# A hybrid decoder layer on eight cores: two places for raw weights alone, some MLP units in pieces, and another order for the projections and for two units' splits

## The chip, the cores and the metric

The kernel runs on one Trainium2 chip, on all 8 of its cores. Every core runs the same program on its own 128 rows of the sequence (and on the rows before them that its attention looks at); the cores don't talk to each other. The metric is the device time in microseconds of the slowest core.

## The reference

One layer, causal, in float32, for 1024 tokens of width 1024. Cut to what matters:

```python
def mixer(xn, ...):
    proj = xn @ w_in                      # u, gv, q, k, v of 512 columns each
    u, gv = gelu(u), gelu(gv)
    a_out = head_rms(u * (w_spatial_masked @ rms_norm(gv) + b))     # per chunk of 128
    sb = stick_breaking_attention(q, k, v)                          # 8 heads of 64
    return (concat(a_out, head_rms(sb)) * head_norm_g) @ w_out
h = x + mixer(rms_norm(x, g0), ...)
h = h + cross_attention(rms_norm(h, g1), rms_norm(mem, g2), w_cq, w_ckv, w_co)   # 4 heads, 256 memory rows
h = h + relu(rms_norm(h, g3) @ w_ff1) ** 2 @ w_ff2                  # hidden 4096
y = rms_norm(h, norm_final_g)
```

## The kernel before, in words

**Products in three parts.** Each operand of a large product is split into a high part, rounded to float32r by ScalarE (`split_hi`, the rows of L313 and L314), and a low part, raw minus high, by VectorE (`split_lo` and L349). TensorE then runs three matmuls for one: high by high, high by low, low by high (`three`, L1124 to L1127).

**Weights in units.** A unit is 4 x 128 rows by 512 columns of a weight matrix: 1 MB, and 12 matmuls of 512 columns. There are 62 (L47 has the first number of each matrix; the MLP's 32 begin at `U_FF` = 30). `PLACE` (L53 to L56) gives each unit one of ten places of 16 KB per partition. SP loads the raw weights into the half of a place that later holds the low part (`W_RAW` and `W_LO` have one address, L143 to L145), so a load has to wait until the unit before in that place was used (`freed`, L356 to L369; `load_unit`, L375 to L396). ScalarE splits after the landing (`weight_hi`, L333 to L339), VectorE after ScalarE (`weight_lo`, L346 to L349), TensorE waits for the low part (`wait_unit`). `pieces` (L67 to L69) says in how many pieces a unit is split: four for the first two units, two up to `U_FF + 3`, one for the rest.

**The order is written out by hand**, once for each engine, and every engine works through its list in order; semaphores hold it to the others. SP issues its loads in the order of their numbers, so a load that waits holds all later ones.

- Projections. TensorE: keys for all heads, then `token_group` calls of 24 matmuls each: V0 to V3, Q, the transposes of Q (`turn`, L1131; after ScalarE's copy `q_scaled`, L562), V4, U, V5, GV, two `logits`, V6, `logits(2)`, V7, the transposes of the spatial weights. ScalarE (L559 to L576) and VectorE (L878 to L888) follow with the splits of Q, of the units for U, of V4, of the second unit for GV, the gelu of U, V5, the two units `U_K2` and `U_K2 + 1`, the gelu of GV. ScalarE then makes the sigmoids of heads 0 and 1 (L585, L591), the values of V6, the split of the memory (8 parts), its squares and the values of V7; `turn_a(0)` waits for those.
- Head loop (8 heads): `turn_a(h)` waits for GpSimd's product of head h (`weigh`, L469), which waits for VectorE's scan (`scan`, L893) and ScalarE's two sigmoids. Beside each head stands one eighth of the memory keys (`mem_keys`) or the spatial product. `mem_keys(4)` reads unit `U_K2 + 3` (two pieces): ScalarE splits one piece behind head 3 and one behind head 4, VectorE its low pieces behind a_T of head 4 (before `scan(6)`) and of head 5 (before `scan(7)`), L965 to L966.
- Then `W_out`, the memory values, the cross attention with `U_CQ` to `U_CQ + 3`, `W_co`, and the MLP: eight groups of 512 hidden columns, each two units of W1 (`expand`) and two of W2 (`shrink`), with `hidden(g)` (relu and square), a transpose and its split in between. ScalarE's list at the start of the MLP is (L797 to L801):

```python
            hidden(0)
            weights_hi(act, ff1_unit(2, 0))
            hidden(1)
            weights_hi(act, ff1_unit(2, 1))
            hidden_hi(0)
```

- Tail: VectorE adds each half of the last sum to h (L1113) and multiplies by the gain (L1115), ScalarE squares it, GpSimd makes the scale (three operations for the two halves, two of them after the second), then VectorE and ScalarE write one half of y each, and SP stores both (L431 to L433).

SBUF is full: W_CQ's second half and the MLP's first units have places whose users before them finish late. The final gain `GF` (one row repeated to all 128 partitions, 0.5 MB) is loaded between `U_FF + 3` and `U_FF + 4`.

Of the kernel before, what the change touches and what calls it, by code (L numbers as in the profile page):

```python
# [16 lines left out]
F32 = mybir.dt.float32  # L17
# [40 lines left out]

def ff1_unit(g, half):
    return U_FF + g + 2 * half if g < 2 else U_FF + 4 + 4 * (g - 2) + half  # L60
# [6 lines left out]
def pieces(u):  # L67

    return 4 if u < U_V else 2 if u < U_FF + 4 else 1  # L69
# [24 lines left out]
def loads_of_place(u):  # L94

    return sum(PLACE[v] == PLACE[u] for v in range(U_V, u + 1))
# [3 lines left out]
TOKEN_GROUPS = ("V0", "V1", "V2", "V3", "Q", "V4", "U", "V5", "GV", "V6", "V7")  # L100
# [24 lines left out]
def build(nc, first, x_later, x_rows, x_own, mem_t, mem_rows, weights, small, w_spatial, v_gain, final_gain, y):  # L125
# [26 lines left out]

    KT = at("keys_T", [P, HEADS // 2, 2, SEQ], F32R, 128)
# [80 lines left out]
    HSUM = [stat(2) for _ in range(3)]  # L234
    HR = [stat(1) for _ in range(3)]
    HR_SQ = stat(1)
# [15 lines left out]
    unit_in = {p: sem(f"unit_in_{p}") for p in HI_KB}  # L252
    w_hi, w_lo, w_used = (sem("w_" + n) for n in ("hi", "lo", "used"))
# [24 lines left out]
    class Rows:  # L278
# [13 lines left out]
        sem(n) for n in ("ff1_done", "hidden_scale", "ff_relu", "ff_sq", "hid_turned", "hid_hi", "hid_lo", "ff2_used"))  # L292
    y_gained, y1_made, y0_made, y_out = (sem("y_" + n) for n in ("gained", "1_made", "0_made", "out"))
# [8 lines left out]
    quarts = (slice(0, QUART), slice(QUART, HALF))  # L302

# [21 lines left out]
    def raw_piece(u, j):  # L325

        return FIRST[:, 4 * u + j:4 * u + j + 1, 1, :] if u < U_V else piece(W_RAW, u, j)
# [5 lines left out]
    def weight_hi(act, u, j):  # L333
# [3 lines left out]
        else:  # L337
            act.wait_ge(unit_in[PLACE[u]], 16 * loads_of_place(u))
# [31 lines left out]

    block = nc.Block()
    with block:

        @block.sync
        def _(sp):  # L375
            def load_unit(u):
                before = unit_before(u)
# [1209 lines left out]
```

## Time and profile before

| | |
|---|---|
| median of 2 runs | 350.03 us (349.23 to 350.84) |
| the profiled execution | 351.58 us |
| its span, first to last instruction, slowest core (2) | 349.1 us |
| spans of the 8 cores | 341.2 to 349.1 us |
| busy on core 2 | TensorE 332.1, weight loads 284.0, VectorE 256.0, ScalarE 237.0, GpSimd 33.3 us |
| DMA on core 2 | 77.90 MB, 223 GB/s on average |

The time is that of the slowest core, and the span is what the trace shows of it; the rest lies ahead of the first and behind the last instruction. Each core has its own landings and its own granted clock. In the rows, L numbers are lines of the kernel before, a row of the timeline is: start, length, engine, line, operation, tiles out<-in, shape, count, and in brackets the engine's idle time just before with what ended it.

### The profile page before, as it was taken

How to read it: one execution, taken by the hardware profiler on the slowest of the kernel's cores; microseconds unless marked ns; L12 is line 12 of the kernel's file. 1: busy time of each engine (PE TensorE's matmuls, PEld its weight loads, DVE VectorE, ACT ScalarE, POOL GpSimd, SP SyncE). 2: the span in 40 equal slices, each digit the busy share in tenths (PEclk: the TensorE clock that was granted, in tenths of full speed). 3: DMA queues.
4: the chain of work that ended last, by engine and by line, in shares of the span. 5: the costliest groups of instructions: out<-in, count | busy, mean ns of one | idle time of the engine just before them, and what ended most of it. 6: DMA issues, size and time to landing. Idle time of an engine off the chain costs nothing.

```text
span 349.1 us, 4542 instructions; the slowest of 8 cores (341.2 to 349.1 us)
## 1 busy us (share of the span) xinstructions
PE 332.1 (95%) x1774; PEld 284.0 (81%) x1774; DVE 256.0 (73%) x289; ACT 237.0 (68%) x324; POOL 33.3 (10%) x40
## 2 busy tenths in 40 slices
PE   7999999998899999979998999999979999999992
PEld 6888888886688899979987888997758888888771
DVE  1666208996946988798747888879849978787883
ACT  3768735848757867575626588687779778677852
POOL 1000020000000642425010010000220000000001
PEclk9999999999999999996999999999998999999998
DMA  7999817409684320783069969759999999999911
GB/s 184 311 325 326 299 42 202 121 0 241 211 254 138 100 83 0 223 222 100 1 200 329 308 185 309 310 161 275 279 337 332 341 335 335 339 332 353 378 44 60
DMA packets 12404, 77.90 MB, mean 223 GB/s; under 512 B 1504, under 2 KB 1504, under 8 KB 3936
## 3 DMA queue, kind: packets, MB, share of 16 engines
q1 hardware_dynamic: 12240, 77.60, 69.7%
q8 instruction: 14, 0.23, 0.3%
q10 hardware_dynamic: 144, 0.02, 0.1%
q14 instruction: 6, 0.05, 0.1%
HBM read 77.09 MB, written 0.52 MB: 222 GB/s over the span
## 4 chain that ended last, share of the span: by engine, by line
PE 72%; DVE 14%; DMA 6%; ACT 4%; issue 2%; POOLq 0%; POOL 0%; DVEq 0%; ACTq 0%
PE ps L1125 21%; PE ps L1126 20%; PE ps L1127 20%; DVE w_lo L349 6%; DMA w_raw<-weights 5%; PE ps L1131 4%; DVE keys_T L318 3%; PE ps L1261 3%; DVE keys_scaled L847 1%; ACT w_hi L313 1%; DMA gains_and_bias<-small 1%; PE ps L1201 1%; DVE q_T_lo L318 1%; PE ps L1202 1%; DVE a_T L318 1%
## 5 line engine op out<-in xcount | busy, mean ns | idle before, releaser
L349 DVE TENSOR_TENSOR w_lo<-w_raw,w_hi 128x1024 fp32r<-128x1024 f32 (+1 forms) x88 | 136.1, 1576 | 31.0 <-ACT w_hi L313 30.9
L313 ACT ACTIVATE w_hi<-w_raw 128x1024 fp32r<-128x1024 f32 (+1 forms) x88 | 113.9, 1332 | 25.6 <-DMA w_raw<-weights 25.4
L1125 PE MATMUL ps<-w_hi,h_T 128*128 128x512 f32 x80 | 32.9, 412 | 2.7 <-DVE w_lo L349 2.2
L1125 PE MATMUL ps<-w_hi,xT_hi 128*128 128x512 f32 x80 | 31.6, 395 | 1.2 <-DVE w_lo L349 1.2
L1126 PE MATMUL ps<-w_lo,h_T 128*128 128x512 f32 x80 | 31.9, 398 | 0.0
L1127 PE MATMUL ps<-w_hi,h_T 128*128 128x512 f32 x80 | 31.8, 397 | 0.0
L1127 PE MATMUL ps<-w_hi,xT_lo 128*128 128x512 f32 x80 | 31.2, 390 | 0.0
L1126 PE MATMUL ps<-w_lo,xT_hi 128*128 128x512 f32 x80 | 31.1, 389 | 0.0
L1125 PE MATMUL ps<-w_hi,ff_hidden_T 128*128 128x512 f32 x64 | 25.3, 395 | 0.1
L1127 PE MATMUL ps<-w_hi,ff_hidden_T 128*128 128x512 f32 x64 | 24.9, 389 | 0.0
L1126 PE MATMUL ps<-w_lo,ff_hidden_T 128*128 128x512 f32 x64 | 24.9, 389 | 0.0
L1127 PE MATMUL ps<-xT_hi,w_lo 128*128 128x512 f32 x60 | 23.4, 390 | 0.0
L1126 PE MATMUL ps<-xT_lo,w_hi 128*128 128x512 f32 x60 | 23.4, 389 | 0.0
L1125 PE MATMUL ps<-xT_hi,w_hi 128*128 128x512 f32 x60 | 23.3, 389 | 0.0
L1125 PE MATMUL ps<-memT_hi,w_hi 128*128 128x256 f32 x64 | 19.4, 304 | 1.9 <-DVE w_lo L349 1.9
L1125 PEld LDWEIGHTS ps<-w_hi,h_T 128*128 128x128 f32 x80 | 15.4, 192 | 6.4 <-issue 2.6
L893 DVE TENSOR_TENSOR_SCAN one_minus_beta<-one_minus_beta 128x1024 f32<-128x1024 f32 x8 | 18.2, 2283 | 2.4 <-ACT one_minus_beta L585 2.2
L313 ACT ACTIVATE keys_T<-keys_scaled 64x512 fp32r<-64x512 f32 x16 | 10.1, 630 | 13.4 <-DVE keys_scaled L847 13.2
L469 POOL TENSOR_TENSOR beta<-beta,one_minus_beta 128x1023 f32<-128x1023 f32 x8 | 16.5, 2066 | 24.3 <-DVE one_minus_beta L893 24.3
L1125 PEld LDWEIGHTS ps<-w_hi,xT_hi 128*128 128x128 f32 x80 | 15.0, 188 | 4.6 <-issue 1.6
L1126 PE MATMUL ps<-memT_lo,w_hi 128*128 128x256 f32 x64 | 18.7, 293 | 0.0
L1127 PE MATMUL ps<-memT_hi,w_lo 128*128 128x256 f32 x64 | 18.7, 292 | 0.0
(212 smaller groups left out, 729.0 us busy)
## 6 DMA issues: line engine op xcount, KB each, us to landing
w_raw<-weights SPq DMA_DIRECT2D x58, 1024.0 KB, 12.2
x_rows<-x_rows SPq DMA_DIRECT2D x4, 1024.0 KB, 20.6
x_and_key_weights<-first SPq DMA_DIRECT2D x7, 512.0 KB, 11.6
x_later<-x_later SPq DMA_DIRECT2D x4, 512.0 KB, 17.3
w_raw_A<-weights SPq DMA_DIRECT2D x1, 1024.0 KB, 6.0
w_raw_B<-weights SPq DMA_DIRECT2D x1, 1024.0 KB, 11.4
memT<-mem_t SPq DMA_DIRECT2D x1, 1024.0 KB, 5.8
mem_rows<-mem_rows SPq DMA_DIRECT2D x1, 1024.0 KB, 7.6
```

Of the source, the lines that this page charges most:

```text
L313: return nc.scalar.activation(out, src, ACT.Copy)
L318: return nc.vector.tensor_tensor(out, src, f32(hi), ALU.subtract)
L349: dve.tensor_tensor(piece(W_LO, u, j), raw_piece(u, j), f32(piece(W_HI, u, j)), ALU.subtract).then_inc(w_lo, 1)
L469: pool.tensor_tensor(BETA[h % 3][:, 0:SEQ - 1], BETA[h % 3][:, 0:SEQ - 1], M[h % 2][:, 1:SEQ], ALU.mult).then_inc(weighed, 1)
L847: nc.vector.tensor_tensor(KS[:, i % 2, :], PS[:, i, :] if half else K_RAW[:, i, :], R[:, halves[half]], ALU.mult).then_inc(k_scaled, 1)
L893: nc.vector.tensor_tensor_scan(m, m, m, 1.0, ALU.mult, ALU.bypass).then_inc(scanned, 1)
L1125: mm(out, s_hi, m_hi, start=first, stop=False)
L1126: mm(out, s_hi, m_lo, start=False, stop=False)
L1127: return mm(out, s_lo, m_hi, start=False, stop=last)
L1131: last = nc.tensor.transpose(PS[:, bank, tok(q)], chunk(k), ident[:, :])
L1201: mm(out, Q_HI[:, odd, f, :], KT[:, f, odd, halves[half]], start=True, stop=False)
L1261: last = mm(PS[:, 2, tok(h % 4)], A_T[h % 2][:, part, tok(tb)], V[:, tb, h, :], start=tb == 0 and part == 0, stop=tb == TB - 1 and part == 1)
```

## The change

**Two places for raw weights alone.** `W_AHEAD[0]` at 76 KB and `W_AHEAD[1]` at 120 KB (8 KB a partition each). Units `U_CQ + 2` and `U_FF` are loaded into the first, `U_CQ + 3` and `U_FF + 1` into the second (`STAGE`); their split parts go to their old places, and the wait for these places moves from SP to ScalarE (`place_free`). `U_CQ + 2` is loaded after the last GpSimd product, ahead of `U_V2[1]`, `U_CQ + 3` in its turn, `U_FF` when `U_CQ + 2` has been split. `O2`, `H2_T` and `JUNK` move to other addresses. `GF` is loaded after unit `U_FF + 11`.

**Pieces.** Units `U_FF + 4` to `U_FF + 7` are split in two pieces. ScalarE splits the first of them before `hidden(0)`, and the second's pieces before and after `hidden(1)`'s place.

**Orders.** V5 and V4 go ahead of U on TensorE, with Q's transposes between V4 and V5; ScalarE and VectorE split V4 before U's units and V5 before GV's second. Both pieces of `U_K2 + 3` are split behind head 4.

**The end.** The last unit's product is computed in two parts of 256 columns in banks 3 and 5; the sum of the other seven groups for these columns is added to h before. Three squares with their own sums, a scaled sum on VectorE, and ScalarE stores its half of y itself.

```diff
+STAGE = {U_CQ + 2: 0, U_CQ + 3: 1, U_FF: 0, U_FF + 1: 1}
...
-    return 4 if u < U_V else 2 if u < U_FF + 4 else 1
+    return 4 if u < U_V else 2 if u < U_FF + 8 else 1
...
-TOKEN_GROUPS = ("V0", "V1", "V2", "V3", "Q", "V4", "U", "V5", "GV", "V6", "V7")
+TOKEN_GROUPS = ("V0", "V1", "V2", "V3", "Q", "V4", "V5", "U", "GV", "V6", "V7")
...
+    W_AHEAD = [at(f"w_ahead{i}", [P, 4, HALF], F32, kb) for i, kb in enumerate((76, 120))]
...
-    O2 = at("cross_out", [P, D], F32, 120)
+    O2 = at("cross_out", [P, D], F32, 72)
...
-    H2_T = at("h2_T", [P, 2, KC, P], F32R, 76)
-    JUNK = at("squares_unused", [P, 2, HALF], F32, 100)
+    H2_T = at("h2_T", [P, 2, KC, P], F32R, 96)
+    JUNK = at("squares_unused", [P, 2, HALF], F32, 104)
...
@@ weight_hi
-            act.wait_ge(unit_in[PLACE[u]], 16 * loads_of_place(u))
+            if u in STAGE:
+
+                act.wait_ge(ahead_in[STAGE[u]], 16 * loads_of_stage(u))
+                place_free(act, u)
+            else:
+                act.wait_ge(unit_in[PLACE[u]], 16 * loads_of_place(u))
@@ load_unit
+                if u in STAGE:
+                    if u == U_CQ + 2:
+
+                        sp.wait_ge(weighed, HEADS)
+                    elif u == U_CQ + 3:
+
+                        sp.wait_ge(w_used, used_count(U_OUT_A + 1))
+                        sp.wait_ge(o_summed, 2)
+                    else:
+
+                        sp.wait_ge(w_lo, piece_count(u - U_FF + U_CQ + 2, pieces(u) - 1))
+                    sp.dma_start(W_AHEAD[STAGE[u]][:, :, :], unit_of(u)).then_inc(ahead_in[STAGE[u]], 16)
+                    return
@@ sync
             for u in range(U_K2 + 2, U_FF + 4):
-                load_unit(u)
+                if u != U_CQ + 2:
+                    load_unit(u)
                 if u == U_OUT_A + 1:
 
                     sp.dma_start(H[:, :], x_own).then_inc(own_in, 16)
-
-            sp.wait_ge(*freed(U_V2[3]))
-            sp.dma_start(GF[:, :], final_gain.to_broadcast([P, D])).then_inc(gf_in, 16)
+                    load_unit(U_CQ + 2)
+
             for u in range(U_FF + 4, N_UNITS):
                 load_unit(u)
+                if u == U_FF + 11:
+
+                    sp.dma_start(GF[:, :], final_gain.to_broadcast([P, D])).then_inc(gf_in, 16)
@@ scalar, projections
+            values_hi(4)
             weights_hi(act, U_U, U_U + 1)
-            values_hi(4)
+            values_hi(5)
             weights_hi(act, U_GVB)
             act.wait_ge(group_done, group_count("U"))
             nc.scalar.activation(U[:, :], PS[:, TOKEN_BANK["U"], :], ACT.Gelu_apprx_tanh, scale=R_OWN).then_inc(u_gelu, 1)
-            values_hi(5)
             weights_hi(act, U_K2, U_K2 + 1)
@@ scalar, head loop
+                if h == 4:
+                    weights_hi(act, U_K2 + 3)
                 if h + 2 < HEADS:
                     one_minus_betas(h + 2)
                     betas(h + 2)
-                    if h == 4:
-                        weight_hi(act, U_K2 + 3, 1)
...
-                if h == 3:
-                    weight_hi(act, U_K2 + 3, 0)
@@ scalar, MLP
+            weights_hi(act, ff1_unit(2, 0))
             hidden(0)
-            weights_hi(act, ff1_unit(2, 0))
+            weight_hi(act, ff1_unit(2, 1), 0)
             hidden(1)
-            weights_hi(act, ff1_unit(2, 1))
+            weight_hi(act, ff1_unit(2, 1), 1)
@@ scalar, tail
+            act.wait_ge(y0_made, 1)
+            act.dma_start(y[:, halves[0]], Y[:, halves[0]]).then_inc(y_out, 16)
@@ vector, projections
+            values_lo(4)
             weights_lo(dve, U_U, U_U + 1)
-            values_lo(4)
+            values_lo(5)
             weights_lo(dve, U_GVB)
-            values_lo(5)
@@ vector, head loop
-                if h in (4, 5):
-                    weight_lo(dve, U_K2 + 3, h - 4)
+                if h == 4:
+                    weights_lo(dve, U_K2 + 3)
@@ vector, tail
+            dve.wait_ge(ff2_used, FG - 1)
+            nc.vector.scalar_tensor_tensor(H[:, halves[1]], PS[:, 7, :], HR_SQ, H[:, halves[1]], ALU.mult, ALU.add).then_inc(early_added, 1)
+            dve.wait_ge(early_added, 1)
+            last_sums = (PS[:, 6, :], PS[:, 3, quarts[0]], PS[:, 5, quarts[0]])
@@ tensor, projections
-            pe.wait_ge(v_lo, 2)
+            pe.wait_ge(v_lo, 3)
+            token_group("V4", 4, U_V, U_V + 1, False)
             pe.wait_ge(q_scaled, 1)
             turn(lambda f: Q[:, tok(f)], 1, range(4), range(4)).then_inc(q_turned, 1)
-            pe.wait_ge(v_lo, 3)
-            token_group("V4", 4, U_V, U_V + 1, False)
+            token_group("V5", 5, U_V, U_V + 1, False)
             pe.wait_ge(v_lo, 4)
             token_group("U", OWN, U_U, U_U + 1)
-            token_group("V5", 5, U_V, U_V + 1, False)
@@ tensor, shrink of the last group, second half of the columns
+                    for bank, cols in zip((3, 5), quarts):
+                        for k in range(4):
+                            wait_unit(u, k)
+                            last = three(PS[:, bank, quarts[0]], HID_T[g % 2][:, 0, tok(k)], HID_T[g % 2][:, 1, tok(k)],
+                                         W_HI[PLACE[u]][:, k, cols], W_LO[PLACE[u]][:, k, cols], k == 0, k == 3)
+                        last.then_inc(r3.done, 1)
```

## Rows read from the trace of the kernel before

**Rows 1.** Cores view: the three cores with the longest spans.

```profile
core 2: 349.1 us, clock 0.981
...
core 5: 346.1 us, clock 0.993
...
core 7: 348.2 us, clock 0.982
```

**Rows 2.** TensorE's timeline, rows after idle time: core 2, then core 7, core 5.

```profile
81.51 0.63 PE L1131 MATMUL ps<-identity,u_gated 128*128 128x128 f32 x4 [1.08 <-ACT u_gated L562]
...
88.81 0.47 PE L1125 MATMUL ps<-w_hi,xT_hi 128*128 128x512 f32 x1 [1.21 <-DVE w_lo L349]
...
156.49 0.39 PE L1125 MATMUL ps<-memT_hi,w_hi 128*128 128x256 f32 x1 [1.91 <-DVE w_lo L349]
...
260.38 0.73 PE L1125 MATMUL ps<-w_hi,h_T 128*128 128x512 f32 x1 [2.17 <-DVE w_lo L349]
...
158.19 0.48 PE L1125 MATMUL ps<-memT_hi,w_hi 128*128 128x256 f32 x1 [2.09 <-DVE w_lo L349]
...
155.97 0.38 PE L1125 MATMUL ps<-memT_hi,w_hi 128*128 128x256 f32 x1 [1.55 <-DVE w_lo L349]
```

**Rows 3.** Windows (busy us, PEclk, DMA share, GB/s): core 2, last row core 7.

```profile
158.00:165.00 7.00, 7.00 (x36) 7.00 (x34) 5.81 (x13) 4.91 (x7) 4.63 (x5) 0.51 0.29 96
...
260.00:264.00 4.00, 3.62 (x9) 2.90 (x10) 2.90 (x3) 4.00 (x4) 0.00 (x0) 0.57 1.02 344
...
158.00:162.00 4.00, 3.81 (x20) 3.81 (x20) 4.00 (x8) 1.11 (x3) 1.59 (x1) 0.57 0.78 313
```

**Rows 4.** ScalarE's timeline in the projections, core 2.

```profile
82.17 2.41 ACT L313 ACTIVATE q_T_hi<-ps 64x512 fp32r<-64x512 f32 x4 [0.81 <-PE ps L1131]
...
105.45 0.69 ACT L576 ACTIVATE gate_v<-ps,row_stats 128x512 f32<-128x512 f32 x1 [0.96 <-PE ps L1127]
...
108.38 1.02 ACT L591 ACTIVATE beta<-ps 128x1024 f32<-128x1024 f32 x1
...
112.97 0.69 ACT L314 ACTIVATE values<-ps,row_stats 128x512 fp32r<-128x512 f32 x1 [1.74 <-PE ps L1127]
```

**Rows 5.** VectorE's timeline in the projections, core 2.

```profile
84.61 2.79 DVE L318 TENSOR_TENSOR q_T_lo<-ps,q_T_hi 64x512 fp32r<-64x512 f32 x4 [2.37 <-ACT q_T_hi L313]
...
87.44 4.63 DVE L349 TENSOR_TENSOR w_lo<-w_raw,w_hi 128x1024 fp32r<-128x1024 f32 x4
```

**Rows 6.** Loads issued between 91 and 96 us (both units of K2): time to landing.

```profile
DMA to landing us min/median/max: 5.8/6.8/7.8
```

**Rows 7.** Timelines around 146 to 157 us, core 2: VectorE (two), ScalarE, GpSimd.

```profile
150.99 2.28 DVE L893 TENSOR_TENSOR_SCAN one_minus_beta<-one_minus_beta 128x1024 f32<-128x1024 f32 x1
...
154.37 2.07 DVE L349 TENSOR_TENSOR w_lo<-w_raw,w_hi 128x1024 fp32r<-128x1024 f32 x1
...
146.47 1.06 ACT L313 ACTIVATE w_hi<-w_raw 128x1024 fp32r<-128x1024 f32 x1 [1.93 <-DMA w_raw<-weights]
...
153.35 2.01 POOL L469 TENSOR_TENSOR beta<-beta,one_minus_beta 128x1023 f32<-128x1023 f32 x1 [5.32 <-DVE one_minus_beta L893]
```

**Rows 8.** DMA issues at 236.1 us and at 319.1 us: KB each, us to landing.

```profile
w_raw<-weights SPq DMA_DIRECT2D x1, 1024.0 KB, 15.7
...
w_raw<-weights SPq DMA_DIRECT2D x1, 1024.0 KB, 15.3
```

**Rows 9.** Windows without an engine: PEclk, DMA share, GB/s, core 2.

```profile
236.00:253.00 17.00, 1.00 1.00 277
...
270.00:334.00 64.00, 1.00 0.98 338
```

**Rows 10.** ScalarE's timeline at the MLP's start, core 2.

```profile
254.84 0.60 ACT L783 ACTIVATE ff_hidden<-ps 128x512 f32<-128x512 f32 x1 [2.04 <-PE ps L1127]
...
256.01 1.90 ACT L313 ACTIVATE w_hi<-w_raw 128x2048 fp32r<-128x2048 f32 x1
```

**Rows 11.** VectorE's timeline in the tail, core 2.

```profile
342.89 0.75 DVE L1113 SCALAR_TENSOR_TENSOR h<-ps,row_stats,h 128x512 f32<-128x512 f32 x1 [1.14 <-PE ps L1127]
```

More of the change, by code:

```diff
@@ L94, in loads_of_place, with loads_of_stage @@
 def loads_of_place(u):
-    return sum(PLACE[v] == PLACE[u] for v in range(U_V, u + 1))
-TOKEN_GROUPS = ("V0", "V1", "V2", "V3", "Q", "V4", "U", "V5", "GV", "V6", "V7")
+    return sum(PLACE[v] == PLACE[u] and v not in STAGE for v in range(U_V, u + 1))
+def loads_of_stage(u):
+    return sum(STAGE.get(v) == STAGE[u] for v in range(u + 1))
+TOKEN_GROUPS = ("V0", "V1", "V2", "V3", "Q", "V4", "V5", "U", "GV", "V6", "V7")
 TOKEN_BANK = {"V0": 0, "V1": 1, "V2": 2, "V3": 3, "Q": 0, "V4": 2, "U": 3, "V5": 0, "V6": 1, "GV": 2, "V7": 0}
@@ L233, in build @@
     XMAX, XNEG, XSUM, XINV = (stat(XH) for _ in range(4))
-    HSUM = [stat(2) for _ in range(3)]
+    HSUM = [stat(2), stat(2), stat(3)]
     HR = [stat(1) for _ in range(3)]
+    H3_PART = stat(1)
     HR_SQ = stat(1)
@@ L252, in build @@
     unit_in = {p: sem(f"unit_in_{p}") for p in HI_KB}
+    ahead_in = [sem(f"ahead_in{i}") for i in range(2)]
     w_hi, w_lo, w_used = (sem("w_" + n) for n in ("hi", "lo", "used"))
@@ L302, in build @@
     quarts = (slice(0, QUART), slice(QUART, HALF))
+    last_parts = (slice(0, HALF), slice(HALF, HALF + QUART), slice(HALF + QUART, D))
     def wide(ap, n):
@@ L325, in raw_piece @@
     def raw_piece(u, j):
-        return FIRST[:, 4 * u + j:4 * u + j + 1, 1, :] if u < U_V else piece(W_RAW, u, j)
+        if u < U_V:
+            return FIRST[:, 4 * u + j:4 * u + j + 1, 1, :]
+        if u in STAGE:
+            n = 4 // pieces(u)
+            return W_AHEAD[STAGE[u]][:, j * n:(j + 1) * n, :]
+        return piece(W_RAW, u, j)
     def raw_x(k, half):
@@ L369, in freed, with place_free @@
                 U_V2[1]: (kv2_done, KC + 4), U_V2[3]: (kv2_done, 2 * KC), U_CO + 2: (r2.done, 1), U_CO + 3: (r2.done, 2)}[u]
+    def place_free(eng, u):
+        if u in (U_OUT_A, U_OUT_A + 1):
+            eng.wait_ge(z_done, HEADS)
+        elif u in (U_OUT_B, U_OUT_B + 1):
+            eng.wait_ge(pv_done, HEADS)
+        elif u == U_FF:
+            eng.wait_ge(s_done, XH)
+        elif u == U_FF + 3:
+            eng.wait_ge(xv_done, XH)
+        elif unit_before(u) is not None:
+            eng.wait_ge(*freed(unit_before(u)))
     block = nc.Block()
@@ L495, in _ @@
             pool.tensor_tensor(HR_SQ, HR[1], HR[1], ALU.mult).then_inc(hidden_scale, 1)
-            row_rstd(r3, 2)
+            pool.wait_ge(h3_summed, 1)
+            pool.wait_ge(r3.squared, 3)
+            step(pool.tensor_tensor(HR[2], HSUM[2][:, 2:3], H3_PART, ALU.add))
+            pool.tensor_tensor(HR[2], HR[2], NEGH[:, 0:1], ALU.pow).then_inc(rstd_made, 1)
         @block.scalar
@@ L1495, in shrink @@
             def shrink(g):
-                for c in range(2):
+                for c in range(2 if g < FG - 1 else 1):
                     u = ff2_unit(g, c)
```

49 lines of the change are left out of this document (25 added, 24 removed).

## The prediction

> **What bounds the kernel now.** I read the cores first. All eight run the same instructions, yet the spans run from 341.2 to 349.1 us; cores 2, 7 and 5 are the long ones, and 2 and 7 have the lowest mean clocks (0.981 and 0.982) [rows 1]. The time is the slowest core's, so a wait that is long only on those cores counts in full. TensorE is busy for 332.1 of 349.1 us on core 2 (the page's first part, in the table above). An edit can therefore gain in three places: where TensorE stands still, where it runs at half clock, and in the tail after its last matmul. Third, the timeline of TensorE: on core 2 its longest idle stretches behind other engines, from 20 us on, are 1.08 and 1.21 us in the projections, 1.91 us in the head loop and 2.17 us at the start of the MLP [rows 2]. On core 7 the third is 2.09, on core 5 1.55 us [rows 2]. Fourth, the windows with their clock. After the 1.91 us wait the mean granted clock from 158 to 165 is 0.51, after the 2.17 us wait it is 0.57 from 260 to 264, and core 7 has 0.57 from 158 to 162 [rows 3]: these are stretches at 1.2 instead of 2.4 GHz. The work in them would at full clock have taken (1 - 0.51) x 7 = 3.4, (1 - 0.57) x 4 = 1.7 and again 1.7 us less. The waits of 1.08 and 1.21 us were followed by no half clock.
>
> **The order of the projections (Q, V4, V5, U).** Removed are the wait of 1.08 us (the transposes of Q wait for ScalarE's copy of Q) and that of 1.21 us (U waits for the first low part of its weights) [rows 2]. But the low part still stands behind Q's split on VectorE, and Q's split now starts one group later. A group of 24 matmuls takes (105.45 - 88.81) / 3 = 5.5 us [rows 2, 4]. The Q group ends at 81.51 - 1.08 = 80.4. V4 follows to 85.9, then the transposes; ScalarE starts Q's split 82.17 - 81.51 = 0.66 us after they start, at 86.5, and takes 2.41 us (to 88.9) [rows 2, 4]; VectorE's four take 2.79 (to 91.7) [rows 5], V4's values, now ahead of the weights, 0.75 (to 92.5; the same operation and shape as the add of rows 11), and the first low piece reaches TensorE 88.81 - 87.44 = 1.4 us later: 93.8 [rows 2, 5]. TensorE has finished the transposes (0.4) and V5 (5.5) at 91.8 to 91.9. So one wait of about 1.9 us replaces 2.29: gain 0.4. Ends: 0 if VectorE's part comes later than this, 1.0 if the values' 0.75 us are hidden.
>
> This wait is as long as the one at 156.49, so it can bring the half clock. Evidence: 1.55 us on core 5 did not, 1.91 and 2.09 did [rows 2, 3]. Price: 0 or 1.7 us, 3.4 at most. I give each core an even chance, so that of the three long cores one very probably has it, and count 1.7.
>
> The second cost is further down. K2's two units take the places of U's, so they are asked for when U is read. U now starts at 93.8, not 88.81: 5.0 us later. The second was issued when U had ended, at 94.6, and landed after 7.8 us [rows 6]; now it is issued at 99.5 and lands at 107.3. On ScalarE the gelu of GV and all sigmoids are queued behind its splits (1.9 us for a unit, [rows 10]): gelu at 109.2 in place of 105.45, and the second sigmoid ends 108.38 + 1.02 - 105.45 = 3.95 us later, at 113.2 [rows 4]. logits(2) needs it when V6 ends, 0.5 us before the 112.97 of the trace: 0.8 us late. ScalarE is 3.85 us late and has 1.74 us of idle time to take it up [rows 4], so 2.1 us stay for the memory splits and V7's values, on which turn_a(0) waits. Cost on TensorE between 0 (a landing in 5.8 us, the other end of rows 6) and 2.1; I take 1.2. Together this edit costs 1.2 - 0.4 = 0.8 us and, with the half clock, 2.5.
>
> **K2's last unit split in one go.** Now VectorE does scan(6) (2.28 us) and the a_T pair before the second low piece, which then takes 2.07 instead of some 1.2 us beside GpSimd's product [rows 7]. With both pieces ahead of scan(6) they are ready some 3 us before TensorE asks: its wait goes. What is late next is scan(6), behind one more piece of 4.63 / 4 = 1.2 us [rows 5], and GpSimd's product of 2.01 us behind it [rows 7], for turn_a(6). On core 2 ScalarE no longer holds the a_T copies back for the landing (it sat idle 1.93 us for it [rows 7]), which gives 1.5 us back; the product ends at about 155.0 to 155.4, TensorE comes at about 155.1. I count 0.35 us of new wait (ends 0 and 1.0). Gain: core 2 1.91 + 3.4 - 0.35 = 5.0, core 7 2.09 + 1.7 - 0.35 = 3.4, core 5 1.55 - 0.35 = 1.2 [rows 2, 3].
>
> That slow piece is where a page bears: the Trainium skill, "SBUF — State Buffer", section "SBUF: two separate sides", says that a VectorE operation with two SBUF inputs and a GpSimd operation lock each other out for a whole instruction. The 2.07 us agree. By it scan(7) may now stand behind the product of head 6 by up to 0.8 us; turn_a(7) comes some 3 us later, so the sum stays.
>
> **Places for raw weights alone.** W_CQ's last two units and MLP's first two are loaded earlier. The first two save nothing directly: none of TensorE's waits of rows 2 stands where they are used, between 196 and 214. The MLP's two leave a queue that is full. A unit issued at 236.1 lands 15.7 us later, one at 319.1 15.3 us later [rows 8]: 334.4 - 251.8 = 82.6 us for 27 units, 3.06 each, while TensorE needs 12 matmuls, half a group of 5.5 us, and a quarter of a set of transposes: 2.84. Two units fewer in that queue bring the 34th unit (the first of MLP's third group) forward by 6 to 8 us. The gain row GF costs the queue 17 x (338 - 277) / 338 = 3.1 us of rate and 1.5 us of bytes [rows 9]; it now comes later in the same stream. By the end the stream is 8 - 4.6 = 3.4 us early, hardly more than TensorE's new lead of 3.5: I count 0.3 us, ends 0 and 3.5. The moved tiles cost nothing: their former users are done.
>
> On the rate, the Trainium skill, "DMA: Bandwidth & Descriptors", section "Bandwidth", gives a core about 358 GB/s when both cores of an HBM domain stream. The trace has 338. At 358 (an estimate from that page) each unit would take 2.93 us, and the end would not wait for weights at all; the trace's rate decides.
>
> **MLP's first units in pieces.** ScalarE is idle for 2.04 us before hidden(0) while the 34th unit lies there, and splits it afterwards in 1.90 us [rows 10]; VectorE follows and TensorE waits 2.17 us [rows 2]. In the new order the split fills the idle time and VectorE has the first piece by 255.6, before TensorE's 258.1. Gain 2.17 + 1.7 us of clock. Next late is the first whole unit of the fourth group, by 0.35 us (ends 0 and 1.9, one whole split). Net 3.5; bounds 1.9 and 3.9.
>
> **The tail.** The last sum has 256 columns instead of 512: the add of 0.75 us [rows 11] and the square behind it shrink, by half at most. TensorE issues 24 half-width matmuls for 12 (+0.2). GpSimd's operations stay two. The last output is issued by ScalarE and no longer behind SP's other issue: a few tenths at most. Net gain 0.5 (0 to 1.0).
>
> **Sum.** Core 2: 349.1 + 0.8 - 5.0 + 0.3 - 3.5 - 0.5 = 341.2. Core 7: 348.2 + 0.8 - 3.4 + 0.3 - 3.5 - 0.5 = 341.9. Core 5: 346.1 + 0.8 - 1.2 + 0.3 - 3.5 - 0.5 = 342.0. With one new half clock of 1.7: 343.7. The profiled execution took 351.58, 2.5 more than its span: 346.2. The median of the runs is 350.03, 1.55 below the profiled one: 344.6, said as 344.5.
>
> **Rivals.**
> - Clean (chance 0.33): no half clock at the new wait, K2's second unit lands in time. 344.6 - 1.7 - 1.2 - 0.3 = 341.4. For: core 5's 1.55 us brought none. Against: 1.91 did, and 7.8 us of landing is a row.
> - The stream of weights bounds the MLP (0.12): TensorE's lead of 3.5 us is waited away at the last units, 344.6 + 3.2 = 347.8. For: 3.06 against 2.84 us a unit and GF in the stream. Against: two units fewer.
> - The long cores' wait is the landing, not the order (0.08): K2's last unit landed when it was needed (0 to 0.2 us to spare on core 2); a later landing now holds a_T back too. The gains of 5.0 and 3.4 shrink to 1: about 347.5.
> - Slower than before (0.03): the gelu and sigmoids behind K2's second unit. If it lands after 15.7 us, as in a full queue [rows 8], not 7.8, 7.9 us go on the path: 352.5. It decides from 5.5 us of extra landing time. Against: at 99.5 only two or three transfers are in flight.
> - The forecast (0.44): 344.5, itself 342.5 to 346.5.
>
> A measurement of this kernel tells about 2% from no change: 343.0 is the bound. Under it lie the clean case and a little of the forecast's: faster 0.36; slower than 357.0: 0.02; the same 0.62. The range is 340 to 349.
>
> **What would show it.** TensorE's row before U: one wait of 1.7 to 2.1 us, released by VectorE, none before Q's transposes. K2's second unit lands near 107, the gelu of GV at 109. No wait at 154 to 157, no half clock there, and a short wait for GpSimd's product. No wait over 0.5 us from 250 to 330. Wrong if U's wait is gone, if the half clock after 158 stays, or if TensorE waits for weights after 300.

## The result, and the profile after

The changed kernel takes 347.54 us (median of 11 runs), the kernel before in the same session 350.63 us (10 runs). The ratio is 0.9907, with a 95% interval of 0.9888 to 0.9926: 3.3 us, or 0.9%, faster, which is within the 2% that this kernel's measurement can tell from no change. 344.5 us was forecast, with a range of 340 to 349. The ratio leaves out the runs in which the cores of one die showed a lower granted clock and the time was some per cent longer (two of the 11, one of the 10).

The profiled execution took 348.18 us. The cores view, against [rows 1]:

```profile
core 1: 343.3 us, clock 0.990
...
core 5: 344.5 us, clock 0.994
core 6: 346.2 us, clock 0.998
```

The longest core is now 6, with a clock of 0.998, where it was core 2 with 0.981. So the half clock no longer makes the longest core. What does stands in the page of core 6, in its chain that ended last:

```profile
PE 55%; DMA 20%; DVE 16%; ACT 5%; POOL 1%; issue 1%; SPq 0%; POOLq 0%; ACTq 0%
DMA w_raw<-weights 18%; PE ps L1184 16%; PE ps L1186 16%; PE ps L1185 16%; DVE w_lo L375 6%; DVE one_minus_beta L946 3%; PE ps L1190 3%; ACT w_hi L329 3%; PE ps L1319 3%; DMA x_and_key_weights<-first 2%; DVE memT_lo L335 1%; DVE a_T L334 1%; DVE q_T_lo L334 1%; ACT q_T_hi L329 1%; POOL row_stats L509 1%
```

In the page of the kernel before (core 2) the first of these lines was:

```profile
PE 72%; DVE 14%; DMA 6%; ACT 4%; issue 2%; POOLq 0%; POOL 0%; DVEq 0%; ACTq 0%
```

TensorE's share of the chain fell from 72 to 55%, that of transfers rose from 6 to 20%: a longer part of the chain is now the time in which weights are on their way.

TensorE's timeline on core 6, its rows after idle time (those of before are [rows 2]):

```profile
93.85 0.47 PE L1184 MATMUL ps<-w_hi,xT_hi 128*128 128x512 f32 x1 [1.86 <-DVE w_lo L375]
...
113.47 0.50 PE L1260 MATMUL ps<-keys_T,q_T_hi 128*128 128x512 f32 x1 [0.93 <-ACT beta L642]
...
130.03 1.19 PE L1319 MATMUL ps<-values,a_T 128*128 128x128 f32 x9 [0.39 <-DVE mem_rstd_rows L1025]
...
169.68 0.41 PE L1190 MATMUL ps<-identity,gate_v 128*128 128x128 f32 x2 [1.15 <-DVE gated_T L335]
...
306.75 0.47 PE L1184 MATMUL ps<-w_hi,h_T 128*128 128x512 f32 x1 [0.68 <-DVE w_lo L375]
...
334.67 0.47 PE L1184 MATMUL ps<-w_hi,ff_hidden_T 128*128 128x512 f32 x1 [0.71 <-DVE w_lo L375]
```

The waits at 154 to 158 us and at 258 to 261 us are gone on all eight cores. In their place stand one of 1.86 us before U, a new one for the second sigmoid (logits(2)), one for the gate's transposes (gated_T; 0.45 us before on a core without half clock), and several for low parts of weights after 290 us. Those are landings: in ScalarE's timeline on core 6 the last two units are split at the moment they land.

```profile
330.28 1.92 ACT L329 ACTIVATE w_hi<-w_raw 128x2048 fp32r<-128x2048 f32 x1 [1.24 <-DMA w_raw<-weights]
332.73 1.92 ACT L329 ACTIVATE w_hi<-w_raw 128x2048 fp32r<-128x2048 f32 x1 [0.54 <-DMA w_raw<-weights]
```

To see where time went, I cut every core's span at TensorE's first matmul of a section, in its timeline. Below are mean and, in brackets, smallest and largest of the eight cores, in one execution of each kernel.

| section of TensorE's timeline | before | after |
|---|---|---|
| start to logits(0) | 105.1 (103.7-106.6) | 104.9 (104.3-105.7) |
| logits(0) to turn_a(0) | 17.31 (all) | 17.96 (17.3-18.5) |
| turn_a(0) to W_out | 51.5 (50.5-54.2) | 51.15 (51.1-51.2) |
| W_out to the MLP's start | 68.2 (67.0-69.4) | 68.1 (67.0-69.5) |
| MLP's start to its first shrink | 21.8 (20.8-22.2) | 18.15 (18.1-18.2) |
| first shrink to TensorE's end | 74.4 (73.8-75.1) | 76.3 (75.4-78.3) |
| TensorE's end to the span's end | 6.27 (all) | 5.69 (all) |
| span, mean / longest | 344.6 / 349.1 | 342.3 / 346.2 |

The start of the MLP gives 3.65 us on average; 1.87 us of it is given back before TensorE's end, and on the longest core more: there the row is 78.3.

### The profile page after: what moved, and what is told of

The parts are those of the page before. It is cut to its first block, busy times and chain, and to the rows that moved or that the text cites. A ratio compares the mean times of both kernels' runs of the same rounds, so it can differ in the third digit from the quotient of the medians.

```text
span 346.2 us, 4589 instructions; the slowest of 8 cores (339.3 to 346.2 us)
## 1 busy us (share of the span) xinstructions
PE 328.1 (95%) x1786; PEld 278.7 (81%) x1786; DVE 256.0 (74%) x297; ACT 236.6 (68%) x330; POOL 34.5 (10%) x39
## 4 chain that ended last, share of the span: by engine, by line
PE 55%; DMA 20%; DVE 16%; ACT 5%; POOL 1%; issue 1%; SPq 0%; POOLq 0%; ACTq 0%
DMA w_raw<-weights 18%; PE ps L1184 16%; PE ps L1186 16%; PE ps L1185 16%; DVE w_lo L375 6%; DVE one_minus_beta L946 3%; PE ps L1190 3%; ACT w_hi L329 3%; PE ps L1319 3%; DMA x_and_key_weights<-first 2%; DVE memT_lo L335 1%; DVE a_T L334 1%; DVE q_T_lo L334 1%; ACT q_T_hi L329 1%; POOL row_stats L509 1%
## 5 line engine op out<-in xcount | busy, mean ns | idle before, releaser
L375 DVE TENSOR_TENSOR w_lo<-w_raw,w_hi 128x1024 fp32r<-128x1024 f32 (+1 forms) x84 | 126.3, 1532 | 38.0 <-ACT w_hi L329 38.0
L329 ACT ACTIVATE w_hi<-w_raw 128x1024 fp32r<-128x1024 f32 (+1 forms) x84 | 106.0, 1303 | 30.0 <-DMA w_raw<-weights 29.8
L1184 PE MATMUL ps<-w_hi,h_T 128*128 128x512 f32 x80 | 32.4, 405 | 1.4 <-DVE w_lo L375 0.9
L1186 PE MATMUL ps<-w_hi,h_T 128*128 128x512 f32 x80 | 31.3, 391 | 0.0
L1185 PE MATMUL ps<-w_lo,h_T 128*128 128x512 f32 x80 | 31.2, 391 | 0.0
L1184 PE MATMUL ps<-w_hi,ff_hidden_T 128*128 128x512 f32 (+1 forms) x68 | 26.2, 385 | 1.2 <-DVE w_lo L375 1.1
L1186 PE MATMUL ps<-w_hi,ff_hidden_T 128*128 128x512 f32 (+1 forms) x68 | 25.7, 378 | 0.0
L1185 PE MATMUL ps<-w_lo,ff_hidden_T 128*128 128x512 f32 (+1 forms) x68 | 25.6, 377 | 0.0
L946 DVE TENSOR_TENSOR_SCAN one_minus_beta<-one_minus_beta 128x1024 f32<-128x1024 f32 x8 | 19.0, 2388 | 1.6 <-ACT one_minus_beta L636 1.5
L1184 PE MATMUL ps<-memT_hi,w_hi 128*128 128x256 f32 x64 | 18.6, 291 | 0.0
L1184 PE MATMUL ps<-w_hi,memT_hi 128*128 128x256 f32 x64 | 18.6, 291 | 0.0
L1185 PE MATMUL ps<-w_lo,memT_hi 128*128 128x256 f32 x64 | 18.1, 283 | 0.0
## 6 DMA issues: line engine op xcount, KB each, us to landing
x_rows<-x_rows SPq DMA_DIRECT2D x4, 1024.0 KB, 20.8
```

Of the source, the lines that this page charges most:

```text
L329: return nc.scalar.activation(out, src, ACT.Copy)
L375: dve.tensor_tensor(piece(W_LO, u, j), raw_piece(u, j), f32(piece(W_HI, u, j)), ALU.subtract).then_inc(w_lo, 1)
L946: nc.vector.tensor_tensor_scan(m, m, m, 1.0, ALU.mult, ALU.bypass).then_inc(scanned, 1)
L1184: mm(out, s_hi, m_hi, start=first, stop=False)
L1185: mm(out, s_hi, m_lo, start=False, stop=False)
L1186: return mm(out, s_lo, m_hi, start=False, stop=last)
```

## The experiments

Ratios are to the kernel before, timed beside each kernel, in one session for e1 to e4, one for e5 to e8 and one for e9 to e12; the changed kernel has 0.9907 [0.9888, 0.9926]. With an interval of 0.2 to 0.4% on each ratio, two kernels have to be 1 to 1.5 us apart before the times tell them apart. The sections come from one execution of each kernel: from one execution to the next the mean span of the eight cores moves by 0.2 to 0.9 us (one standard deviation).

**e1: the kernel before with the new order of the projections alone.**

```diff
@@ ScalarE; VectorE with the low parts in the same order
+            values_hi(4)
             weights_hi(act, U_U, U_U + 1)
-            values_hi(4)
+            values_hi(5)
             weights_hi(act, U_GVB)
...
-            values_hi(5)
```

TensorE computes V4, Q's transposes, V5, U instead of Q's transposes, V4, U, V5.

> The kernel before with one part of the change: the new order of V4, V5, U and Q's transposes on TensorE, ScalarE and VectorE. Theory (the order only moves the wait): one wait of about 1.9 us before U instead of two (1.1 + 1.2), half clock behind it on some cores, the second sigmoids late for logits(2) by 0 to 0.9 us; TensorE starts turn_a(0) 0.2 to 0.9 us later than before, and the time is 0 to 2 us above the kernel before. Rival (the record's clean case): no half clock, K2's units in time; turn_a(0) starts 0.4 us earlier and the time falls by 0.4 us.

Ratio 1.0041 [1.0008, 1.0073]: 1.4 us slower, inside the theory's 0 to 2. The loss is known from the times alone: the profiled execution was e1's fastest (348.7 us, the others 350.4 to 351.7), and the mean span of its cores, 343.2 us, is below the 344.6 of before. The wait before U is 1.84 to 1.87 us on all cores. Three cores (0, 1, 4) have the half clock behind it, the others not. The windows from 93 to 97 us of cores 1 and 2 (busy us of each engine, PEclk, DMA share, GB/s):

```profile
93.00:97.00 4.00, 4.00 (x13) 3.12 (x12) 4.00 (x5) 2.70 (x3) 0.00 (x0) 0.57 0.00 0
...
93.00:97.00 4.00, 4.00 (x19) 3.30 (x18) 4.00 (x5) 2.75 (x3) 0.00 (x0) 1.00 0.19 23
```

Where it comes, the section from Q's transposes to logits(0) takes 20.5 instead of 18.9 us: 1.6 us. The rival's 0.4 us gain shows only as an earlier logits(0) on the cores without it (103.4 to 104.0; one had 105.7), and logits(0) to turn_a(0) takes up to 0.9 us of it back (17.3 to 18.2, not 17.31). It also brings a wait of 0.39 us for mem_rstd_rows, which the kernel before had on core 7 alone, with 0.23 us.

**e2: the kernel before with both pieces of the memory keys' last unit split behind head 4.**

```diff
+                if h == 4:
+                    weights_hi(act, U_K2 + 3)
                 if h + 2 < HEADS:
...
-                        weight_hi(act, U_K2 + 3, 1)
...
-                if h == 3:
-                    weight_hi(act, U_K2 + 3, 0)
@@ VectorE
-                if h in (4, 5):
-                    weight_lo(dve, U_K2 + 3, h - 4)
+                if h == 4:
+                    weights_lo(dve, U_K2 + 3)
```

> The kernel before with one part of the change: both pieces of the memory keys' last unit are split behind head 4. Theory: the wait of 1.5 to 2.1 us at 154 to 157 us and the half clock after it go on every core, and a new wait for VectorE's column scaling at the first transposes behind the head loop (gated_T, about 166 us) takes 0.7 us back: 1.5 to 3.5 us faster. Rival (the wait was for the landing, not for the order): the wait stays at 1 us or more and the time falls by less than 1 us.

Ratio 0.9936 [0.9904, 0.9968], 2.2 us faster: the theory. turn_a(0) to W_out takes 50.52 us on every core, where before it took 50.5 to 50.7 on four cores, 51.3 to 51.4 on cores 0 and 5, 53.0 on core 7 and 54.2 on core 2. So this edit gives nothing to a core that had no half clock and only a 0.7 us wait; all that it removes is the spread. What it brings is in TensorE's timeline of core 7:

```profile
168.98 0.41 PE L1129 MATMUL ps<-identity,gate_v 128*128 128x128 f32 x2 [1.15 <-DVE gated_T L319]
```

What the half clock cost on core 2 can be read from TensorE's busy time in this section, before and in e2 (windows: busy us of each engine, PEclk, DMA share, GB/s):

```profile
122.56:176.75 54.19, 52.25 (x407) 50.97 (x406) 45.37 (x59) 34.99 (x55) 16.36 (x12) 0.94 0.34 99
```

```profile
122.52:173.04 50.52, 49.26 (x407) 47.81 (x406) 45.19 (x59) 34.88 (x55) 16.38 (x12) 1.00 0.33 112
```

52.25 - 49.26 is 3.0 us. With the wait of 1.91 us that is 4.9, and the new wait for gated_T, which core 2 didn't have at all before, takes 1.15 back: 3.7 us, the 54.2 to 50.5.

**e3: the kernel before with the MLP's pieces and ScalarE's order at its start alone.**

```diff
-    return 4 if u < U_V else 2 if u < U_FF + 4 else 1
+    return 4 if u < U_V else 2 if u < U_FF + 8 else 1
...
+            weights_hi(act, ff1_unit(2, 0))
             hidden(0)
-            weights_hi(act, ff1_unit(2, 0))
+            weight_hi(act, ff1_unit(2, 1), 0)
             hidden(1)
-            weights_hi(act, ff1_unit(2, 1))
+            weight_hi(act, ff1_unit(2, 1), 1)
```

> The kernel before with one part of the change: units U_FF + 4 to U_FF + 7 in two pieces and ScalarE's new order at the start of the MLP; no places for raw weights alone. Theory A (the weight stream bounds the MLP's end whatever the lead is): the 2.2 us wait at 257 us and its half clock go, but TensorE then waits 2 to 3 us more for weights after 290 us, and the time falls by less than 1.5 us. Theory B (the order of ScalarE's list was the bound): the end comes 3 us earlier and no wait over 0.5 us stands after 290 us. Either way the first shrink starts 2.5 to 4 us earlier if the 34th unit has landed when ScalarE is free, less if it hasn't.

Ratio 0.9949 [0.9925, 0.9973], 1.8 us faster, between the two theories. The section to the first shrink is the changed kernel's 18.15 us, without the places for raw weights: the 34th unit had landed. After it, cores 0, 4 and 6 take 76.3 to 76.7 us to TensorE's end, cores 1 and 2 73.8, as the cores of before that wait for nothing there. Core 6 has these:

```profile
318.10 0.47 PE L1126 MATMUL ps<-w_hi,ff_hidden_T 128*128 128x512 f32 x1 [0.88 <-DVE w_lo L349]
327.95 0.47 PE L1126 MATMUL ps<-w_hi,ff_hidden_T 128*128 128x512 f32 x1 [0.93 <-DVE w_lo L349]
```

**e4: the changed kernel with the two places unused.**

```diff
-STAGE = {U_CQ + 2: 0, U_CQ + 3: 1, U_FF: 0, U_FF + 1: 1}
+STAGE = {}
...
-                if u != U_CQ + 2:
-                    load_unit(u)
+                load_unit(u)
...
-                    load_unit(U_CQ + 2)
```

> The changed kernel with the two places for raw weights unused: every unit is loaded into its own place, as before. Theory A (the stream bounds the end, so a stream that starts later costs): units of the MLP's third and fourth group land 3 to 6 us later, TensorE's waits for weights after 290 us grow by 2 to 4 us, and the time is 2 to 4 us above the changed kernel, near that of the kernel before. Theory B (the places save nothing that matters, as the record has for two of the four units): within 0.5 us of the changed kernel.

Ratio 0.9921 [0.9886, 0.9956], not to be told from the changed kernel. First shrink to TensorE's end takes 75.9 us on average (76.3 with the places). The 34th unit lands at 242.4 us on average, 1.6 us later than with the places, but the last one is not later (86.3 us after the MLP's start, 86.7 with them), and theory A's added 2 to 4 us of waits didn't come: the places save nothing here.

**e5: the changed kernel with U's first unit split ahead of Q's split.**

```diff
+            weights_hi(act, U_U)
             act.wait_ge(q_turned, 1)
...
-            weights_hi(act, U_U, U_U + 1)
+            weights_hi(act, U_U + 1)
@@ VectorE, ahead of its wait for q_hi
+            weights_lo(dve, U_U)
```

> The changed kernel, but ScalarE and VectorE split the first of U's two weight units ahead of Q's split. Theory (the low part of U's weights waits only because it is queued behind Q's split on VectorE): the 1.85 us wait before U goes on every core, and with it the half clock behind it; logits(0) start at 102.0 to 102.5 us, where the changed kernel has 104.3 to 105.8; turn_a(0) starts at 120 us or a little later; if nothing takes it back, the time falls by 2 to 3.5 us. Rival (the weight stream bounds the end on the slow cores, so an early lead is waited away there): turn_a(0) is earlier by 2 us, but TensorE's waits for weights after 290 us grow, and the time falls by less than 1 us.

Ratio 0.9879 [0.9848, 0.9909], 1.0 us below the changed kernel with overlapping intervals. The wait and the half clock are gone on all cores, and turn_a(0) starts at 120.9 instead of 122.9 on average, 2.0 us earlier. What becomes of this lead differs by core. First shrink to TensorE's end rises to 78.7 and 78.0 us on cores 0 and 1, which have 3.0 and 2.6 us of waits for weights after 285 us: there the rival holds. On average that section grows by only 0.3 us (76.3 to 76.6), and the mean span falls by 1.8 us, nearly the whole lead. The times, 1.0 us apart with 1.3 us of uncertainty, don't decide between theory and rival.

**e6: the changed kernel with GF loaded after the last unit.**

```diff
-                if u == U_FF + 11:
+                if u == N_UNITS - 1:
                     sp.dma_start(GF[:, :], final_gain.to_broadcast([P, D])).then_inc(gf_in, 16)
```

> The changed kernel, but the gain row GF is loaded after the last unit. Theory (the end is bound by the last unit's landing, and GF stands in that stream): the last unit lands 1.5 to 3 us earlier after the MLP's start than in the changed kernel, TensorE's waits for weights after 290 us shrink to under 1 us on each core, and the time falls by 1 to 2.5 us. GF lands 2 to 3 us after the last unit, some 5 us before VectorE reads it. Rival (TensorE's own work bounds the end, GF is hidden): the time is the same within 0.5 us.

Ratio 0.9874 [0.9844, 0.9903], 1.2 us below. The last landing comes 84.6 us after the MLP's start, not 86.7, first shrink to TensorE's end takes 74.3 us, not 76.3, and no core has more than 0.3 us of waits for weights after 285 us. The windows from 240 to 285 us, the changed kernel on core 6 and e6 on core 7:

```profile
240.00:285.00 45.00, 44.52 (x207) 36.07 (x206) 38.03 (x36) 36.88 (x45) 4.51 (x4) 1.00 1.00 315
```

```profile
240.00:285.00 45.00, 44.52 (x206) 35.98 (x205) 40.49 (x38) 40.30 (x48) 4.51 (x4) 1.00 1.00 328
```

The last two columns say that both queues are full (share 1.00), and that the stretch with the gain row in it moves 315, the one without 328 GB/s. These are two different cores; over all eight the stretch has 322 GB/s with the row and 331 without it, and each core is slower with it. So the row costs its bytes and some rate.

**e7: the changed kernel with the last four units in two pieces.**

```diff
-    return 4 if u < U_V else 2 if u < U_FF + 8 else 1
+    return 4 if u < U_V else 2 if u < U_FF + 8 or u >= N_UNITS - 4 else 1
```

> The changed kernel, but the last four units are split in two pieces each. Theory (landing bound): behind the last landing stand a whole split on ScalarE (1.92 us), a whole one on VectorE (2.29) and the last product; with halves TensorE can start 2 us earlier on a unit that has just landed, so the distance from the last landing to TensorE's end falls from 7.4 to 7.8 us to under 7 on the cores that wait, and the time falls by 0.5 to 2 us. Rival (TensorE's own work is the bound, or the eight added instructions cost as much): same within 0.5 us.

Ratio 0.9917 [0.9884, 0.9951]: no gain by the time, as the rival has it, though with three runs behind it a gain of under 1 us can't be excluded, and first shrink to TensorE's end is 75.1 us on average, not 76.3. The distance from the last landing to TensorE's end fell from 7.8 to 7.0 us on average, 7.7 on the worst core. On core 7 a wait of another kind had taken its place, for ScalarE, which stood behind a landing with hidden() next in its list:

```profile
327.37 0.66 PE L1190 MATMUL ps<-identity,ff_hidden 128*128 128x128 f32 x4 [1.02 <-ACT ff_hidden L834]
```

**e8: e5, e6 and e7 together.**

> The changed kernel with all three: U's first unit ahead of Q's split, GF after the last unit, the last four units in two pieces. If the projections' lead isn't waited away and the stream no longer bounds the end: 4 to 6 us below the changed kernel, about 342 us. If the stream bounds it still: the last unit's landing, less whatever the lead brought forward, sets the end and the time falls by 2 to 3 us.

Ratio 0.9782 [0.9748, 0.9816], three runs: 1.25% or 4.4 us below the changed kernel. (Against the kernel before this interval reaches across the 2% line; those of e9 to e12 lie below it.) By the times the three edits alone gave 1.0, 1.2 and nothing, but the five intervals taken together leave 2.6 us, with 2.6 us of uncertainty, for what e8 has more than their sum. By the mean spans of the profiled executions they gave 1.8, 1.1 and 0.9, which is 3.8, and e8 3.7: no more than the sum. First shrink to TensorE's end is 73.9 to 74.2 us on every core, without a wait for weights. The lead that the stream had eaten on e5's cores 0 and 1 is kept on every core here.

**e9: e8 with gated_T's low part ahead of a weight's on VectorE.**

```diff
-                    weight_lo(dve, U_V2[0], 1)
                     merged_lo(0)
+                    weight_lo(dve, U_V2[0], 1)
```

> The kernel of e8 (all three edits), but VectorE makes the low part of the gate's transposes (gated_T) ahead of the low piece of the first memory-value unit. Theory (the 1.15 us wait at 166 to 170 us that splitting the memory keys' unit in one go made longer is VectorE's queue: a 1.2 us low piece, itself waiting for ScalarE, stands ahead of gated_T): that wait goes or falls under 0.3 us on every core, the segment from the gate's transposes to W_out takes 8.2 to 8.6 us, not 9.5, and the time falls by about 1 us against e8. Rival (W_out's landings, 173 to 195 us, bound that stretch): the wait goes, but the segment from W_out to W_cq grows by as much, and the time is the same within 0.4 us.

Ratio 0.9731 [0.9704, 0.9757], the fastest version with e12: median 341.09 us against 351.06 before. VectorE's timeline, first of the changed kernel, then of e9, both core 6:

```profile
166.95 0.41 DVE L334 TENSOR_TENSOR mem_keys_T<-ps,mem_keys_T 128x256 fp32r<-128x256 f32 x1
167.28 1.21 DVE L375 TENSOR_TENSOR w_lo<-w_raw,w_hi 128x1024 fp32r<-128x1024 f32 x1
```

```profile
164.51 0.41 DVE L334 TENSOR_TENSOR mem_keys_T<-ps,mem_keys_T 128x256 fp32r<-128x256 f32 x1
164.84 1.12 DVE L335 SCALAR_TENSOR_TENSOR gated_T<-ps,gains_and_bias,gated_T 128x128 fp32r<-128x128 f32 x4
```

turn_a(0) to W_out takes 49.99 us instead of e8's 51.16, and W_out to the MLP's start doesn't grow (68.65 after 68.90): the theory, and not its rival.

**e10: e8 with the second memory-key unit split after the sigmoids.**

```diff
-            weights_hi(act, U_K2, U_K2 + 1)
+            weights_hi(act, U_K2)
...
                 betas(h)
+            weights_hi(act, U_K2 + 1)
@@ VectorE
             scan(1)
+            weights_lo(dve, U_K2 + 1)
```

> The kernel of e8, but the second memory-key unit is split after the first four sigmoids on ScalarE and after scan(1) on VectorE. Theory (as the record has it: GV's gelu and the sigmoids are queued behind that unit, whose landing at 104 to 107 us makes them late): the wait of 0.5 to 1.5 us before logits(2) goes on every core, the segment from logits(0) to turn_a(0) takes 17.3 to 17.5 us, not 17.8 to 19.1, and the time falls by about 1 us against e8. Rival (the landing of the memory itself, 110 us, then holds the 8 splits and turn_a(0) back): the logits' wait goes, the segment stays over 18.

Ratio 0.9757 [0.9739, 0.9775], overlapping with e8. The logits' wait goes, but logits(0) to turn_a(0) still takes 18.2 us. So the rival's 'over 18' came, but not for its reason: the memory has landed, and VectorE's eight low parts of it are late, behind the two low pieces that this edit puts ahead of them. TensorE, then VectorE, then GpSimd, on core 3:

```profile
119.20 0.36 PE L1188 MATMUL ps<-memT_hi,w_hi 128*128 128x256 f32 x1 [0.60 <-DVE memT_lo L335]
```

```profile
112.42 7.03 DVE L335 SCALAR_TENSOR_TENSOR memT_lo<-memT,gains_and_bias,memT_hi 128x256 fp32r<-128x256 f32 x8
```

```profile
112.89 2.17 POOL L517 TENSOR_TENSOR beta<-beta,one_minus_beta 128x1023 f32<-128x1023 f32 x1
...
116.67 2.11 POOL L517 TENSOR_TENSOR beta<-beta,one_minus_beta 128x1023 f32<-128x1023 f32 x1
```

Two of the eight, begun 0.2 us after GpSimd's products, took 2.22 us each, five others 0.47. The trace agrees with what the Trainium skill says of the two engines ("SBUF — State Buffer", section "SBUF: two separate sides"), that one can lock the other out for a whole instruction.

**e11: e8 with the two places unused** (STAGE empty, as in e4).

> The kernel of e8 with the two places for raw weights unused. If the places bring landings forward where the stream would otherwise bound (MLP's start here is about as early as TensorE can be): waits for weights between 255 and 335 us of 1 us or more come back on some cores, and the time is 0.5 to 2 us above e8. If they save nothing, as e4 against the changed kernel showed within 0.5 us: the same as e8 within 0.5 us.

Ratio 0.9775 [0.9755, 0.9794]: the same as e8. The last landing comes 1.5 us later after the MLP's start (86.1, not 84.6), so the places do move landings; but TensorE ends only 0.4 us later, and GF, now last in a later stream, adds as much in the tail (6.08 us on average, up to 6.5, not 5.69).

**e12: e9 and e10 together.**

> The kernel of e8 with the edits of e9 and e10 together. If both waits are on the path and the stream leaves room: about 2 us below e8, 339.5 to 341 us. If the weight stream takes the lead back: waits for weights of 1 to 2 us after 285 us return, and the time is the same as e8 within 0.7 us.

Ratio 0.9724 [0.9701, 0.9747], 2.0 us below e8 and the same as e9. GF's landing shows on some cores (tail up to 6.6 us).

## Why the forecast was too low, step by step

The range held (347.5 lies in 340 to 349), and so did "within 2%"; the likeliest case didn't. It was 3.0 us too low, and the time came out at the rival to which I had given 0.12, the weight stream bounding the MLP (347.8). That is partly a coincidence of numbers: that rival's mechanism took 3.5 us on the longest core and 1.9 on average, and the rest of the miss lies elsewhere, as the steps show. The other rival near this number, the late landing of K2's last unit (347.5), is out, since that wait is gone on all cores. Of the three signs that I had named for being wrong, one came: TensorE waits for weights after 300 us, by 0.3 to 1.4 us at a time on seven cores.

**Projections.** Mechanism and sizes held on the longest core. One wait of 1.86 us before U (1.9 said). On core 6 K2's second unit is split at 107.57 and GV's gelu starts at 109.49 (landing at 107.3 and gelu at 109.2 said); logits(2) is 0.93 us late (0.8), turn_a(0) 1.2 us (1.2; 0.65 on average over the cores):

```profile
107.57 2.01 ACT L329 ACTIVATE w_hi<-w_raw 128x1024 fp32r<-128x1024 f32 x2 [2.76 <-DMA w_raw<-weights]
109.49 0.67 ACT L627 ACTIVATE gate_v<-ps,row_stats 128x512 f32<-128x512 f32 x1
```

(One number of the working was off: ScalarE's lateness of 3.85 us is 109.2 - 105.45 = 3.75, which moves the bound of 2.1 to 2.0 and nothing else.)

The half clock came on cores 1, 3 and 5 at 1.6 us (an even chance and 1.7 said), but not on the longest, so the 1.7 us that I added to the slowest core were not paid there. e1 shows the whole edit as a loss of 1.4 us (0.3 to 2.6), e5 that a different order of two splits removes wait and half clock together.

**K2's last unit.** The wait and its half clock went on every core. The gain was mis-sized: from core 2 before to core 6 after, turn_a(0) to W_out fell from 54.2 to 51.15, 3.0 us, where 5.0 was said; on the other cores it is between 1.9 (core 7) and a loss of 0.6. The step that failed is "what is late next": I named GpSimd's product with 0.35 us. TensorE waits for that for 0.07 us. In the trace the next late thing is VectorE's queue at the gate's transposes: 1.15 us on every core, 0.7 us more than before on a core without half clock and 1.15 more on core 2; e2 shows it with this edit alone, e9 removes it. The price of the half clock was too high as well, 3.0 us by the two windows at e2, not 3.4. Another 0.6 us is not of this edit: e2 has 50.5, the changed kernel 51.15. 0.4 of it is the wait for mem_rstd_rows, which e1 shows to come with the projections' order; for the remaining 0.2 there is no experiment.

**Places for raw weights, and the weight stream.** That W_CQ's two units save nothing held: W_out to the MLP's start is 68.2 before and 68.1 after. The term "end waits for weights 0.3 us" was the large miss: from first shrink to TensorE's end the cores take 1.9 us more than before on average, and core 6 takes 3.5 more than core 2 did. The step behind it, "forward by 6 to 8 us", was too large: the 34th unit landed 4.4 us earlier on average (240.8 against 245.2). Between the two longest cores it is 8.6 us (243.3 on core 6, 251.9 on core 2 before), but that compares with a core that was late already; core 6 had it at 242.6 before. From there to the last unit the stream took 88.0 us on average, not 84.7, and on core 6 89.4, not the 82.6 of core 2 before plus the 4.6 that I allowed for GF. So the last landing, counted from the MLP's start, came only 1.1 us earlier (86.7 against 87.8), where 3.4 was said. Between the longest cores it is 1.7 us (332.7 against 334.4), and the time from issue to landing grew along the way. The issue rows of core 6 at 237.5 and at 315.3 us:

```profile
w_raw<-weights SPq DMA_DIRECT2D x1, 1024.0 KB, 9.9
```

```profile
w_raw<-weights SPq DMA_DIRECT2D x1, 1024.0 KB, 17.4
```

A second error was to set the stream's lead of 3.4 us against the MLP's 3.5 alone. TensorE's whole lead stands against it, that of the head loop too: on core 6 it reached the first shrink 5.8 us before core 2 had (262.2 against 268.0). So first shrink to TensorE's end is 78.3 us there; 73.95 is what e9 needs without a wait. 4.4 us of it are the stream: 2.1 stand in the rows as idle time for low parts of weights, the rest lies in the matmuls around each stop, which start further apart. e6 settles the cause: 0.5 MB less in that stream brings the section to 74.3 on average, from 76.3. e4 and e11 show that the two places matter less than GF's position; why the lead that they give the 34th unit is gone by the last one stays open. Why core 6 had the slowest stream of the eight isn't settled; e5 has it on cores 0 and 1.

**MLP's start.** 3.5 us said net; 22.1 to 18.1 is 4.0 on a core with half clock, 2.65 on one without. The 0.35 us for a next late unit didn't appear. e3 shows that this edit alone does it, and that weights take back up to 2.9 us of it (76.7 against 73.8, on core 6) without any places.

**Tail.** 0.5 said, 0.58 measured on every core (6.27 to 5.69), and 0.17 us for the narrower matmuls (73.78 to 73.95; 0.2 said).

**The sum on the longest core**, from core 2 before to core 6 after: -0.4 and +1.2 (projections), -3.0 (head loop), +0.4 (W_out to the MLP, landings), -4.0, +3.5 (stream), -0.6: 349.1 to 346.2. The forecast for core 2 without half clock was 341.2. The 5.0 us above it are the MLP (0.5 gained, not 3.2: 2.7), K2's unit (2.0) and W_out's landings (0.4, not foreseen). That the forecast missed by only 3.0 is owed to the 1.7 us of half clock in it, which core 6 didn't pay, to core 5 as its longest core (342.0), and to the profiled execution's own 2.0 us outside the span, where 2.5 was used. These three take 1.7, 0.8 and 0.5 us off the 5.0, and 0.9 us comes back, because the median lies only 0.6 us below the profiled execution, where 1.55 was used.

## What to carry to other kernels

A wait removed early is worth only what the resource that ends last can follow: before summing gains, compare the lead that TensorE will have with the slack between the last landing and TensorE's end (here 8.5 us on core 2, of which 7.4 were needed, the smallest distance on any core). The time is that of the slowest core, and it can hide what an edit does on the others: three edits that by the time alone gave 1.0, 1.2 and 0 us gave 4.4 together, while the mean spans of the cores had them at 1.8, 1.1 and 0.9. So judge a small edit by its sections on all cores too, and try it together with the others. When a stretch of one engine's list is made longer, or another engine is made to arrive earlier, look at every later wait between the two, not at the first: the wait for gated_T stands 13 us behind the one that was removed.

## What the runs showed of the hardware

The same wait didn't always bring the same clock. In the five kernels with the 1.84 to 1.87 us wait before U (changed, e1, e4, e6, e7) 14 of 40 cores had a half clock behind it, for 1.6 us; the 2.17 us wait at the MLP's start had it on 6 of 8 cores in the kernel before, on 3 in e1 and on 5 in e2, where that stretch of the kernel is unchanged. And a broadcast row of 0.5 MB took about as long from issue to landing as the 1 MB units around it. In e6, on core 7, both were issued between 312 and 320 us:

```profile
w_raw<-weights SPq DMA_DIRECT2D x2, 1024.0 KB, 15.7
final_gain<-final_gain SPq DMA_DIRECT2D x1, 512.0 KB, 16.7
```
